# Depthwise convolution over 8 time phases, regrouped through DRAM, in an eight-core decoder trunk

**Trace summary.** How to read it: one execution, slowest core, us unless ns; L and a number is a source line. 1 busy time by engine, 2 the same in 40 slices (tenths; PEclk the granted TensorE clock), 3 DMA queues, 4 the chain that set the end, 5 groups by cost and what they waited for, 6 DMA issues and landing times.

```text
span 3412.6 us, 50495 instructions; the slowest of 8 cores (3369.4 to 3412.6 us)
## 1 busy us (share of the span) xinstructions
PE 3242.9 (95%) x15791; PEld 1553.4 (46%) x16080; DVE 1763.0 (52%) x3008; ACT 1428.4 (42%) x2741; POOL 661.8 (19%) x996
## 2 busy tenths in 40 slices
PE   6689999899998999999998999999999899999998
PEld 2444544444453444544444444444444444454443
DVE  5466424763366533674347743476435763267433
ACT  3265322663336521474324732266332653137421
POOL 2222103220032100330014200132003220033000
PEclk9899999999999999999999999999999999999999
DMA  8965964754555544454557244354455544435441
GB/s 155 188 143 90 159 117 78 162 106 80 112 168 122 83 80 75 107 110 75 104 120 200 53 89 80 84 113 100 75 111 148 143 87 75 79 101 109 78 75 62
DMA packets 147137, 366.35 MB, mean 107 GB/s; under 512 B 32960, under 2 KB 54720, under 8 KB 146880
## 3 DMA queue, kind: packets, MB, share of 16 engines
q0 software_dynamic: 66048, 227.58, 38.4%
q1 hardware_dynamic: 80288, 134.48, 13.5%
q10 hardware_dynamic: 544, 1.05, 0.1%
HBM read 530.81 MB, written 34.60 MB: 166 GB/s over the span
## 4 chain that ended last, share of the span: by engine, by line
PE 81%; DMA 7%; DVE 5%; issue 3%; POOL 2%; ACT 1%; SPq 1%; DVEq 0%; POOLq 0%; ACTq 0%
PE ps L363 45%; PE ps L619 26%; PE ps L525 6%; DMA arena<-wts 3%; DMA arena<-arena 2%; PE ps L562 1%; DVE arena L1000 1%; PE ps L421 1%; ACT arena L761 1%; PE ps L545 1%; DMA arena<-xT 1%; POOL arena L1373 1%; DVE arena L998 1%; DVE arena L1069 1%; DMA wvw<-arena 1%
## 5 line engine op out<-in xcount | busy, mean ns | idle before, releaser
L363 PE MATMUL ps<-arena 128*128 128x512 bf16 x8148 | 1831.6, 382 | 74.9 <-DMA arena<-wts 46.2
L363 PEld LDWEIGHTS ps<-arena 128*128 128x128 bf16 x8320 | 815.0, 98 | 1052.7 <-issue 101.0
L619 PE MATMUL ps<-arena 128*128 128x512 bf16 x4019 | 883.6, 379 | 4.2
L1194 DVE TENSOR_TENSOR arena<-arena 128x512 bf16<-128x512 f32 x512 | 354.4, 692 | 525.7 <-ACT arena L838 525.7
L619 PEld LDWEIGHTS ps<-arena 128*128 128x128 bf16 x4096 | 400.8, 98 | 483.3
L1311 POOL DMA_DIRECT2D arena<-wts x400 | 214.7, 544 | 1787.2 <-PE ps L363 914.4
L838 ACT ACTIVATE arena<-ps 128x512 f32<-128x512 f32 x512 | 305.5, 597 | 575.1 <-PE ps L363 568.9
L789 ACT ACTIVATE arena<-arena 128x512 bf16<-128x512 f32 x320 | 230.7, 721 | 435.0 <-DVE arena L1221 353.9
L678 ACT ACTIVATE arena<-arena 128x512 bf16<-128x512 f32 x392 | 238.7, 616 | 278.0 <-DVE arena L1221 269.0
L945 DVE TENSOR_TENSOR arena<-arena 128x512 f32<-128x512 f32 x392 | 268.6, 689 | 163.5 <-ACT arena L678 163.0
L1219 DVE TENSOR_TENSOR arena<-ps,arena 128x512 f32<-128x512 f32 x128 | 88.6, 692 | 462.7 <-PE ps L619 462.7
(11 more groups left out here) (93 smaller groups left out, 1905.3 us busy)
## 6 DMA issues: line engine op xcount, KB each, us to landing
arena<-wts POOLq DMA_DIRECT2D x400, 512.0 KB, 7.8
arena<-xT SPq DMA_DIRECT2D x54, 512.0 KB, 8.5
arena<-wbf SPq DMA_DIRECT2D x48, 576.0 KB, 5.0
arena<-waq SPq DMA_DIRECT2D x32, 512.0 KB, 15.7
arena<-wvw SPq DMA_DIRECT2D x32, 512.0 KB, 6.9
outT<-arena SPq DMA_DIRECT2D x32, 512.0 KB, 2.9
arena<-bands POOLq DMA_DIRECT2D x16, 576.0 KB, 9.9
wbf<-arena SPq DMA_DIRECT2D x16, 576.0 KB, 13.3
```

The lines of the kernel that those rows point to most:

```text
L363: ins = e.matmul(ps, lhsT=w3[:, k, jj * 128:(jj + 1) * 128], rhs=rhs(k), start=(k == 0), stop=(k == 7))
L619: ins = e.matmul(ps, lhsT=wk(p, 128)[:, k % 16, :], rhs=part(hid, k, s), start=(k == 0), stop=(k == 31))
L1194: e.tensor_tensor(out=part(hid, cc * 4 + j, s), in0=t.full, in1=t.full, op=ALU.mult).then_inc(hidd.hit(*key), 1)
```

**Old kernel.**

- time, median of 3 runs: 3393.66 us
- profiled execution, slowest core: span: 3412.6 us (cores 3369.4 to 3412.6)
- TensorE busy: 3242.9 us, 95%
- VectorE / ScalarE / GpSimd busy: 1763.0 / 1428.4 / 661.8 us
- mean granted TensorE clock, this core: 0.982
- moved by DMA: 366.35 MB, 107 GB/s
- chain that ended last: TensorE 81%, DMA 7%, VectorE 5%

**Computes.**

```python
u = rms_norm(x, norm_mix_g)
b_a, c_a, h_a, v_b, g_b = split(u @ w_in)             # 512 channels each
y_a = b_a * causal_dwconv(c_a * h_a, conv_a_w)        # 3 taps
cb  = causal_dwconv(v_b * sigmoid(g_b), conv_b_w) + conv_b_bias   # 31 taps
y_b = silu(layer_norm(cb, ln_b_g, ln_b_b))
x = x + concat(y_a, y_b) @ w_out
x = x + cross_attention(rms_norm(x), rms_norm(mem))   # 4 heads, 256 memory rows
x = x + square(relu(rms_norm(x) @ w_up)) @ w_down     # 4096 hidden
```

**Change tried.** The number of phases PH goes from 4 to 8: 32 groups of 16 channels, 5 bands each, over 128 columns. The regrouping goes through scratch in DRAM, both ways. The bands are built on chip, from a table of taps and a mask, by VectorE and GpSimd, stored to DRAM once per layer and read from there in every pass, the first too. The mixer's input is multiplied by its RMS factor before the projection (`normed`). The down projection takes its 16 groups in the order of `down_order`. The convolution now stands between the first and the second half of the taps (C/H). The folding is split into keys (after the first taps) and values (after the third gate). Half of the final norm is done during the last groups of the down projection. The diff's core:

```diff
-PH = 4
+PH = 8
-GC = 2
+GROUP = NM * 128
+TAPS = NM * PH
+GB = 4
+NBK = NG // GB
+GS = 3
+NCV = (NG + GS - 1) // GS
-SLOT = GC * NM * 128
+SLOT = 2048
...
+def down_order():
+    o = [(0, 0), (1, 0)]
+    for m in range(6):
+        o += [(m, 1), (m + 2, 0)]
+    return o + [(6, 1), (7, 1)]
...
+        def build_band(e, l, b, sig):
+            out = batch[l][b].full.rearrange("p (k c) -> p k c", c=CH)
+            taps = tapt[l].full[:, GB * TAPS * b:GB * TAPS * (b + 1)].unsqueeze(2).to_broadcast([128, GB * TAPS, CH])
+            e.tensor_tensor(out=out, in0=taps, in1=mask.unsqueeze(1).to_broadcast([128, GB * TAPS, CH]),
+                            op=ALU.mult).then_inc(sig.hit(l, b), 1)
...  # TensorE: convolution
-                for cc in range(8):
-                    p = take("c" if n < nlayers else "b", ...)
-                    for gg in range(GC):
-                        for i in range(2):
-                            q.wait_ge(si[g // 4][i], n)
+                ps_ = [take("b", l * NWB_L + W_CONV + i) for i in range(NCV)]
+                for g in range(NG):
+                    q.wait_ge(gld[g // 8], n)
                     for m in range(NM):
                         ins = e.matmul(...)
...  # TensorE: order of a pass
-                gates(n, 0)
-                taps(n, 0)
-                gates(n, 1)
-                taps(n, 1)
-                conv(n)
-                if n == 0:
-                    fold(0)
-                gate_b(n)
+                gates(n)
+                taps(n, 0)
+                if n == 0:
+                    fold_keys()
+                conv(n)
+                taps(n, 1)
+                gate_b(n)
+                if n == 0:
+                    fold_values()
                 attend(n)
...  # VectorE
-            def gate_in(n, s, j):
-                e.tensor_tensor(out=tmps[b].full, in0=psums[bank_of[key]], in1=RA[s].full, op=ALU.mult)
+            def normed(n, s, k, src):
+                q.wait_ge(rr, "R", n, "mix", s)
+                e.scalar_tensor_tensor(out=part(xg, k, s), in0=src, scalar=vcol(n % nlayers * NV_L + V_MIX + k), in1=RA[s].full,
+                                       op0=ALU.mult, op1=ALU.mult).then_inc(xgm.hit(n, s, k), 1)
...  # VectorE: down projection, after its 15th group (d == 14)
+                        if l == nlayers - 1:
+                            for c in range(8):
+                                final(n, 0, c)
+                        else:
+                            for c in range(8):
+                                normed(n + 1, 0, c, h[0].c(c))
...  # GpSimd: part of the layer norm
+            def centre(n, u):
+                blk = cb.r3(GB * u, GB * (u + 1))
+                q.wait_ge(lnm, n, 0)
+                e.tensor_tensor(out=blk, in0=blk, in1=row(ln_m), op=ALU.subtract).then_inc(lcp.hit(n, u), 1)
+                if u >= 4:
+                    e.tensor_tensor(out=blk, in0=blk, in1=wide(n % nlayers * NV_L + V_LNG + GB * u), op=ALU.mult)
...  # SyncE's queue
-        def layout_in(q, n, half): ...
-        def layout_out(q, n, s, half): ...
+            def store_glu(n, jp):
+                for s in range(NS):
+                    for jj in range(2):
+                        q.wait_ge(glud, "V", n, s, 2 * jp + jj)
+                e.dma_start(out=gscr[2 * jp:2 * jp + 2].rearrange("j q (p t) -> p j q t", t=CW), in_=glu.full[...])
+            def load_glu(n, jp):
+                q.wait_ge(gst[jp], n)
+                for j in (2 * jp, 2 * jp + 1):
+                    e.dma_start(out=glc.r3(8 * j, 8 * j + 8, HM, HM + CW), in_=gscr[j].rearrange("q (c a t) -> (q c) a t", c=CH, t=CW))
+            def store_y(n, j):
+                q.wait_ge(ybd, n, 2 * j + 1)
+                e.dma_start(out=yscr[j].rearrange("q (c x) -> (q c) x", c=CH), in_=yb.full[:, 8 * j * CW:8 * (j + 1) * CW])
+            def load_y(n, j):
+                q.wait_ge(yst[j], n)
+                e.dma_start(out=ycat.full[:, (4 + j) * TT:(5 + j) * TT].rearrange("p (q t) -> p q t", q=PH), in_=yscr[j].rearrange("q (p t) -> p q t", t=CW))
```

More of the change, by code:

```diff
@@ L56 @@
 V_EPSQ = V_FINAL + 9
-NV = V_FINAL + 10
+V_MASK = V_FINAL + 10
+NV = V_MASK + CH
 class Buf:
@@ L260, in build_nc @@
+        mask = vec.full[:, V_MASK:V_MASK + CH]
         full = signal("full")
[L261 to L264, removed]
+        xgm, xgd, mn, ini = signal("xgm"), signal("xgd"), signal("mn"), signal("ini")
@@ L270, in build_nc @@
+        bst = [signal(f"bst{b}", 16) for b in range(NBK)]
         xa = [signal(f"xa{i}", 16) for i in range(8)]
@@ L396, in gates, with norm_sum @@
-                free((sg, sv), ("V", n, 1, 2 * jp + 1))
+                        in_group("V", n, sv[jp], 1, s, 2 * jp + 1)
+                for jp in range(2):
+                    free((sg[jp], sv[jp]), ("V", n, 1, 2 * jp + 1))
+            def norm_sum(n):
+                key = ("LN", n)
+                ps = bank(key, 7)
+                q.wait_ge(ini, "bones")
+                q.wait_ge(lad, n, NBK - 1, 0)
+                q.wait_ge(lad, n, NBK - 1, 1)
+                for i, src in enumerate((ln_sb, ln_qb)):
+                    for u in range(GB):
+                        ins = e.matmul(ps[:, i * CW:(i + 1) * CW], lhsT=bones.full, rhs=src.c(u), start=(u == 0), stop=(u == GB - 1))
+                ins.then_inc(full.hit(*key), 1)
@@ L443, in gate_b @@
-                free(ps_, ("B", n, 1, 3))
[L445 to L455, removed]
-                                           rhs=memn[l].c(k), start=(k == 0), stop=(k == 7))
-                    ins.then_inc(full.hit(*key), 1)
-                    free((p,), key)
@@ L460, in prod, with mem_proj @@
-            def prod(l, hd):
+                for s in range(NS):
+                    for j in range(4):
+                        in_group("B", n, ps_[j // 2], j % 2, s, j)
+                free(ps_, ("B", n, 1, 3))
+            def mem_proj(l, hd, which):
+                p = take("f", l * NW_L + (C_K, C_VP)[which] + hd)
+                key = ("K", l, hd, which)
+                ps = bank(key)
+                q.wait_ge(loaded(p), p)
+                w3 = wk(p, 256)
+                for eb in range(2):
+                    for k in range(8):
+                        q.wait_ge(mn, l, k)
+                        ins = e.matmul(ps[:, eb * 256:eb * 256 + 256], lhsT=w3[:, k, eb * 128:(eb + 1) * 128],
+                                       rhs=memn[l].c(k), start=(k == 0), stop=(k == 7))
+                ins.then_inc(full.hit(*key), 1)
+                free((p,), key)
@@ L508, in y_ready, with y_part, tok_sum @@
                     else:
-                        for a in range(PH):
-                            for i in range(2):
-                                q.wait_ge(so[a][i][s], n)
+                        q.wait_ge(yld[k - 4], n)
+                def y_part(k, s):
+                    return part(ycat, k, s) if k < 4 else phased(ycat, k, s)
                 def out(s, m):
-                    group(("O", n, s, m), wo[m // 2], m % 2, lambda k: phased(ycat, k, s), lambda k: y_ready(s, k))
+                    group(("O", n, s, m), wo[m // 2], m % 2, lambda k: y_part(k, s), lambda k: y_ready(s, k))
+                def tok_sum(s):
+                    key = ("R", n, "tok", s)
+                    ps = bank(key, 7)
+                    q.wait_ge(ac, n, "O", s, 7)
+                    for tb in range(4):
+                        ins = e.matmul(ps[:, tb:tb + 1], lhsT=accb[s].full[:, tb * 128:(tb + 1) * 128], rhs=ones.full[:, 0:1],
+                                       start=True, stop=True)
+                    ins.then_inc(full.hit(*key), 1)
                 def score(s, i):
@@ L749, in norm @@
-            def norm(n):
+                    for jp in range(2):
+                        for jj in range(2):
+                            key = ("G", n, s, 2 * jp + jj)
+                            q.wait_ge(full, *key)
+                            gate_tile[key] = tmp((glud,), ("V",) + key[1:])
+                            e.activation(out=tmps[gate_tile[key]].full, in_=psums[bank_of[key]], func=AF.Sigmoid).then_inc(gate.hit(*key), 1)
+                        if s == 0 and jp == 0 and n:
+                            if l > 0:
+                                chan(("R", n, "mix", 1), RA[1], -0.5)
+                            else:
+                                chan(("R", n - 1, "fin", 1), RC[1], -0.5)
@@ new lines, in taps_first @@
+            def taps_first(n):
+                if n == 0:
+                    for b in range(3, 6):
+                        q.wait_ge(bst[b], 0)
+                copy_c(n, 0, 0)
+                copy_c(n, 0, 1)
+                tap_now(n, 0, 0)
+                copy_c(n, 1, 0)
+                tap_now(n, 0, 1)
+                copy_c(n, 1, 1)
+                tap_now(n, 1, 0)
+                tap_now(n, 1, 1)
+            def conv(n):
+                for b in range(NBK):
+                    q.wait_ge(cbv, "cv", n, b)
```

(181 more changed lines are left out.)

1051 lines of the change are left out of this document (488 added, 563 removed).

**Predicted.** The prediction took TensorE, busy 95% of the span, to bound the kernel and summed 3394 - 55 - 25 - 6 + 16 - 10 = 3314 us. It forecast 3315 us, 8 in 10 between 3245 and 3390.

**After the run.** Run time went up by 4.8%.

The changed kernel takes 3560.04 us (median of 4 runs) against 3400.39 us beside it: a ratio of 1.0482, 95% interval 1.0452 to 1.0513, so it is slower by about 160 us. Ratios leave out executions in which one die ran at a lower clock than the other; the medians do not, so where a median and a ratio disagree the ratio counts.

What follows compares the result with a forecast made beforehand.

Steps and rivals of the forecast that it cites:

- the gate output's round trip: Second half of the gate output, out to DRAM and back in every pass: 2 us a pass more, 16 us in all.
- The wait before the output projection stays: TensorE's wait before the output projection, 33.5 us in all before the change, was forecast to stay as it was.
- 25 us less at the start: Start of the kernel: bands built on chip leave ring slots free for weights, so TensorE idles 25 us less.
- The convolution: Convolution's matmuls: 160 of 56 ns a pass, 9.0 us against 16.1 us, 55 us less over 8 passes.
- The weights' waits in later passes: Passes after the start: weight waits, part of 46.2 us, shrink by 10 us, as GpSimd's queue has less ahead.
- The shorter end: End of the kernel: only half of the final scaling is left there, about 6 us less.
- The strongest way to the other side: Each pass waits 13 us more for two round trips and normed input, start gains nothing: near 3430 us; slower given 0.09.

**Why the prediction was wrong.**

It forecast 3315 us, 80 us faster; the kernel became about 160 us slower (1.0482, 1.0452 to 1.0513). The main cause is new waiting of TensorE in the mixer of every pass: its idle time went from 169.7 to 336.5 us, and its mean granted clock from 0.982 to 0.958. Two places make up most of it. Another order of SyncE's queue gave back about 75 us by itself (ratio 1.0258), and giving the norm's gain and bias back to ScalarE gave 67 us on top of the part of that order that moves the input loads (1.0323 to 1.0128).

- **The convolution's own bands: left out of the sum.** The prediction priced the gate output's round trip through DRAM (16 us) and left out that the bands too are loaded in every pass, behind whatever SyncE's queue holds. The round trip's wait was 5.1 us in all; the bands' was 109.9 us, 86 of it in the three passes that begin a tile, where output stores and input loads stand ahead of the last bands in SyncE's queue (the last piece took 30.4 us from issue to landing, 6.5 us in a pass without them). With the input loads alone put behind the bands the kernel took 3512.21 us, 48 less; with the second half's output stores behind them too the ratio was 1.0258 (1.0202 to 1.0315) and the wait at the tiles' begin was gone. The Trainium skill, "DMA: Bandwidth & Descriptors", section "Queues, rings and completion order", says that a DMA engine takes the descriptors of one ring in order; the 30.4 against 6.5 us agree, and so does the wait that went when the order alone was changed.
- **"The wait before the output projection stays": it doubled, from 33.5 to 67.2 us.** The prediction carried this wait over and did not count what the norm now asks of GpSimd and VectorE. GpSimd got twelve instructions a pass (mean and gain), and although VectorE has twelve in place of sixteen, they keep it busy longer, 109.2 us over the run in place of 84.7: its multiplication by the row factor went from 682 to 1203 ns, and took 678 ns only where GpSimd was still. With gain and bias given back to ScalarE, on top of the input loads behind the bands, the time fell from 3512.21 to 3444.72 us and the wait for VectorE from 55.4 to 11.6 us.
- **"25 us less at the start": 25.5 us more to the mark behind the first attention (280.4 to 305.9 us).** The argument was that ring slots come free for weights, and they did: behind the very first weights, TensorE's waits for weights at the start fell from 29.7 to 11.3 us. What failed is that the new form's own waits there got no price. The first projection began at 41.89 us in place of 16.66, since it needs the first normed input, which the prediction named but did not count; the convolution waited 23.8 us for its bands, where it had waited 6.6; and TensorE waited 13.9 us for ScalarE, which was held until bands were stored. That building bands on GpSimd would stop VectorE was missed. One normed input took 17.25 us instead of 0.75, as long as GpSimd was building bands. Without building and storing, the profiled start was 20.8 us shorter, though the timed runs (ratio 1.0164, 1.0113 to 1.0215, against 1.0155, 1.0135 to 1.0175 with it) do not separate that. Even so the start was only 2.1 us shorter than before the change (278.3 against 280.4 us), with a wait of 24.2 us for the bands' loads still in it.
- **The convolution: right.** 160 matmuls at 56 ns were forecast, 9.0 us a pass; in a pass without a wait its 160 took 9.15 us. Over the run its busy time fell by 41.6 us of the 55 forecast, as some of it ran at the lower clock behind a wait (12.85 us in pass 2, behind the wait of 29 us).
- **The weights' waits in later passes: right, and too small.** In the projection helper they fell from 27.5 to 12.4 us, by 15 where 10 were forecast.
- **The shorter end: 1.3 us of the 6 forecast.**
- **The strongest way to the other side** named waits in every pass and no gain at the start, 3430 us. Its direction was the right one, its place only in part: TensorE waited 5.1 us over the run for the gate output's round trip, not at all for y's, and at most 0.3 us a pass for the normed input behind the first pass.

The causes do not add up. With output stores, input loads and gain all moved, the ratio was 1.0155 (1.0135 to 1.0175), no better than with the outputs left ahead (1.0128): the queue then delayed y, and the output projection waited 47.7 us for it. Some 50 us of the 160 remain by the ratio. The profiled execution has 36.5 us more than before: 19 us up to the end of the first attention and 37 us over the three passes that begin a tile, with the other stretches 19 us shorter. Its longest waits that are new or longer are those for the transfers of y (47.7 us, where the copies on the chip had cost 32.1), the first convolution's wait for its bands (24 us), and a wait for the token sum (26.4 us over 8 passes, 1.0 before), whose cause stays open: doing VectorE's additions earlier took only 4.8 us off it.

**What to carry to other kernels.**

When work is taken off the engine that bounds, list every transfer and every engine that the new form needs just before that engine's next step, and ask of each queue what stands ahead of it at its worst moment, here the change of tile, not the average pass. If a ring is shorter than what a stage needs, its last pieces are always asked for late, so nothing large may go into their queue at that time. Work given to GpSimd beside a full VectorE is not free: compare the length of the same VectorE instruction with and without it.

**What the runs showed of the hardware.**

- A VectorE instruction with both inputs in SBUF (here `arena`) stood still while GpSimd worked: 17.25 us in place of 0.75 while four GpSimd products ran one after the other (23.10 to 41.18 us). In the norm the same multiplication took 1379 ns on average beside a GpSimd operation and 678 ns without one. The Trainium skill, "SBUF — State Buffer", section "Who interferes with whom", says that a VectorE instruction with two SBUF inputs contends with a GpSimd instruction that reads SBUF, since its second input comes through a shared read interface. The trace agrees; here the wait lasted until the last of four GpSimd instructions, not until the next end of one. With one input in `ps` an instruction took 0.68 us beside GpSimd too.
- A transfer's time is that of its queue: the same 320 KB took 6.5 us, and 30.4 us behind 512 KB loads and stores of its own queue, with the DMA engines about as busy both times (share 0.99, and 0.71 to 1.04).
- Issuing can be the wait: behind four output stores that were still under way, SyncE needed 8.65, 7.89 and 7.74 us to issue three loads of 512 KB, and 0.40 us for one at another time.
- A wait of TensorE costs more than itself: in the 29 us wait of pass 2 the granted clock fell from 1.00 to 0.50, and the 10 us behind it ran at 0.83.
